# Two column halves for the output projection and first LayerNorm, three more loading slots, and a new order of two w_out loads

**Profiler page.** The page is one execution under the profiler, slowest core; times in us unless marked ns, Lnnn a source line. Parts: engine busy times, 40 slices in busy tenths (PEclk is TensorE's granted clock), DMA queues, the critical chain, the costliest instruction groups (busy, mean ns, idle before and its releaser), DMA issues.

```text
span 722.2 us, 5954 instructions; the slowest of 8 cores (715.1 to 722.2 us)
## 1 busy us (share of the span) xinstructions
PE 522.9 (72%) x2178; PEld 263.4 (36%) x2178; DVE 371.6 (51%) x674; ACT 141.4 (20%) x250; POOL 146.4 (20%) x152
## 2 busy tenths in 40 slices
PE   6989989999999999847755554455555655455555
PEld 6667746688478855313211111111111111111112
DVE  3676889887421005445574845744444344344444
ACT  4565452514522122200110100100000000000001
POOL 1001000011000001136233343333322233323301
PEclk9999999999999999987956656655666566756557
DMA  8998897659999789999999999999999999999993
GB/s 242 326 338 269 305 314 264 198 188 271 313 347 322 270 285 328 351 339 347 327 325 339 344 344 334 332 338 344 347 321 345 340 338 348 312 341 343 345 341 123
DMA packets 33517, 225.43 MB, mean 312 GB/s; under 512 B 3912, under 2 KB 4936, under 8 KB 7120
## 3 DMA queue, kind: packets, MB, share of 16 engines
q0 software_dynamic: 18432, 134.23, 54.6%
q1 hardware_dynamic: 12768, 84.15, 34.6%
q10 hardware_dynamic: 2288, 6.67, 3.7%
HBM read 224.49 MB, written 0.54 MB: 312 GB/s over the span
## 4 chain that ended last, share of the span: by engine, by line
DMA 48%; PE 34%; DVE 9%; issue 6%; ACT 1%; POOL 1%; POOLq 0%; SPq 0%; DVEq 0%; ACTq 0%
DMA raw<-peer_u,idx 41%; PE psum L870 7%; PE psum L896 6%; PE psum L847 6%; PE psum L834 5%; DMA raw<-weights 5%; PE psum L860 3%; DMA raw<-peer_v,idx 3%; PE psum L919 2%; PE psum L977 1%; PE psum L1102 1%; PE psum L987 1%; DVE junk L1411 1%; DVE conv_pr L1203 1%; DVE conv_y L1213 1%
## 5 line engine op out<-in xcount | busy, mean ns | idle before, releaser
L1102 PE MATMUL psum<-raw,spread 128*64 128x512 f32 x512 | 202.1, 935 | 161.0 <-DMA raw<-peer_v,idx 135.8
L1411 DVE SCALAR_TENSOR_TENSOR junk<-raw,x 128x2048 f32<-128x2048 f32 x64 | 146.6, 2291 | 175.3 <-DMA raw<-peer_u,idx 175.2
L1102 PEld LDWEIGHTS psum<-raw,spread 128*64 128x64 f32 x512 | 49.1, 188 | 312.4 <-DVE spread L1420 174.3
L508 POOL DMA_INDIRECT raw<-peer_u,idx x64 | 60.2, 940 | 249.3 <-DVE junk L1411 221.8
L1133 DVE TENSOR_TENSOR raw_low<-raw,hi 128x1024 fp32r<-128x1024 f32 x56 | 67.3, 1238 | 49.7 <-ACT hi L558 49.5
L811 ACT ACTIVATE gelu<-dots 128x1 f32<-128x1 f32 x64 | 12.5, 202 | 342.9 <-DVE junk L1411 342.8
L508 POOL DMA_INDIRECT raw<-peer_v,idx x64 | 68.4, 1069 | 19.5 <-issue 19.2
L558 ACT ACTIVATE hi<-raw 128x1024 fp32r<-128x1024 f32 x56 | 56.7, 1053 | 46.5 <-DMA raw<-weights 35.5
L834 PE MATMUL psum<-actT,hi 128*128 128x512 f32 x128 | 43.6, 425 | 8.1 <-DVE raw_low L1133 8.1
L483 POOL TENSOR_TENSOR bias_t<-bias_t,pars 128x512 f32<-128x512 f32 x8 | 10.2, 1275 | 173.2 <-DMA bias_t<-bias_rows 173.2
L847 PE MATMUL psum<-actT,hi 128*128 128x512 f32 x128 | 41.6, 406 | 0.9 <-DVE raw_low L1133 0.9
(11 more groups left out here) (180 smaller groups left out, 519.5 us busy)
## 6 DMA issues: line engine op xcount, KB each, us to landing
raw<-weights SPq DMA_DIRECT2D x71, 1024.0 KB, 15.1
raw<-x_loads SPq DMA_DIRECT2D x4, 1024.0 KB, 13.6
x_rest<-x_restT SPq DMA_DIRECT2D x3, 832.0 KB, 16.0
bias_t<-bias_rows ACTq DMA_DIRECT2D x16, 128.0 KB, 6.5
raw<-weights SPq DMA_DIRECT2D x2, 512.0 KB, 9.6
gb<-gb_second ACTq DMA_DIRECT2D x1, 1024.0 KB, 6.5
gb<-gb_first ACTq DMA_DIRECT2D x1, 1024.0 KB, 14.5
keysT<-keys_t ACTq DMA_DIRECT2D x1, 1024.0 KB, 11.7
```

The costliest lines, as they stand in the source:

```text
L508: nc.gpsimd.indirect_dma_start(row_buffer(slots[s]), None, table[0], bass.IndirectOffsetOnAxis(idx[:, j:j + 1], 0)).then_inc(arrived[s], 16)
L1102: last = nc.tensor.matmul(psum[h * OWN:(h + 1) * OWN, ACC[b], :], spread[:, j % SPREADS, :], row_buffer(v_slots[j % len(v_slots)])[:, (2 * ...
L1411: nc.vector.scalar_tensor_tensor(junk[:, j % 2, :], row_buffer(u_slots[s]), 1.0, x1[:, :], ALU.mult, ALU.mult, accum_out=dots[:, j:j + 1]) ...
```

**Old kernel.**

| | us |
|---|---|
| median of 3 runs | 723.83 |
| lowest and highest run | 723.82, 726.55 |
| the profiled execution's own time | 723.98 |
| its span, slowest core (core 4) | 722.2 |
| spans of cores 0 to 7 | 720.6, 717.2, 715.7, 720.8, 722.2, 717.3, 719.9, 715.1 |
| busy on core 4: TensorE, VectorE, GpSimd, ScalarE | 522.9, 371.6, 146.4, 141.4 |
| moved by DMA on core 4 | 225.43 MB |

**Computes.**

```python
proj = x @ w_in                                  # q | k | v | glu, D x 5120
attn = rms_norm(diff_attention(q, k, v)) * subln_g * (1 - lambda_init)   # 8 heads x 128
conv = silu(layer_norm(depthwise_conv31(glu)))                         # 1024 channels
mix  = concat([attn, conv]) @ w_out                                    # D x D
x    = layer_norm(alpha * x + mix) * ln1_g + ln1_b
q2   = x @ wq                                                          # D x D
e, g = top 16 of 128 x 128 product keys, for each of 8 heads, softmax
ffn  = sum over 8 x 16 experts of  g * gelu(x . u_table[e]) * v_table[e]
x    = layer_norm(alpha * x + ffn) * ln2_g + ln2_b
```

**Change tried.** Parts, by what they do:

- **w_out in two column halves.** An O or A unit is now one row tile (128 rows) of w_out and two column blocks, b and b + 2. Column half 0 is summed in partitions 0 to 63 and half 1 in partitions 64 to 127, in two banks. So the low half needs no copy and no add. Alpha times x is added by VectorE in `add_mix`, not by TensorE. LayerNorm runs on 128 partitions x 1024 columns, and its halves' moments are joined by two small matmuls (`join_first`). GpSimd and ScalarE no longer take part of the columns. x1 is then copied to the other half by three ScalarE copies in place of one.
- **Head norm.** `subln_g` is applied in the copy to `mixT`, and the root's table is loaded before the last V unit.
- **Slots.** 18 slots for all loads: the two that served only up to V now serve to the end, and slot 17 (over `pT_lo`) is new; slot 15 is free earlier. `x_own`, `gb1` and small tensors move elsewhere.
- **Order.** The loads O 12 and O 14 (and so the units O 12 to O 15) move ahead: behind the third and fourth X load, before the last six V loads. They stood behind the last V load.
- **Fillers.** 14 filler matmuls before the head transposes, 7 and 10 around `join_first`, 2 before the first W unit, in place of 24, 5 and 2.

```diff
-ROOMS = RAW_SLOTS + KEY_SLOTS + 6
-VALUE_ROOMS = 2
+LATE_KEY_SLOTS = 2
+ROOMS = RAW_SLOTS + KEY_SLOTS + 6 + LATE_KEY_SLOTS
-LOADS = ("KGGGGG" * 2 + "KGG" + "GQ" * 4 + "K" + "QQKQQKKK" + "O" * 5 + "XOXVVXVVXVVVVOO" + "A" * 8 + "W" * 16)
+LOADS = ("KGGGGG" * 2 + "KGG" + "GQ" * 4 + "K" + "QQKQQKKK" + "O" * 5 + "XOXVVXOVVXOVVVV" + "A" * 8 + "W" * 16)
+def query_tile(r):
+    return (0, 8, 4, 12)[r // 2] + r % 2 * UK
...
-           + [at("O", 0)] + [at("O", 3)] * 3 + [at("O", 7), at("V", KT - 1)] + [at("K", 14)] * VALUE_ROOMS)
+           + [at("O", 0)] + [at("O", 3)] * 3 + [at("O", 7)] + [at("K", 14)] * LATE_KEY_SLOTS + [at("X", 7)])
...
-        rooms = ROOMS + (VALUE_ROOMS if 2 * l + 1 <= at("V", KT - 1) else 0)
-        slots.append(min(range(rooms), key=lambda s: free[s]))
+        slots.append(min(range(ROOMS), key=lambda s: free[s]))
...
-            def gamma_beta():
...
             def head_squares():
+                nc.scalar.activation(ms[:, 0:1], rsum[:, 0:1], ACT.Sqrt).then_inc(ms_ok, 1)
+                act.wait_ge(ms_ok, 1)
                 act.wait_ge(unit_used, at("V", KT - 1) + 1)
...
-            def low_rows(cb):
-            def centre():
+            def first_deviation():
+                act.wait_ge(ln_square, 1)
+                nc.scalar.activation(ln_rstd[:, :], ln_var[:, :], ACT.Sqrt, bias=EPS).then_inc(ln_std, 1)
...
-            def rows_unit(u, part, cb, r):
+            def rows_unit(u, part, b, r):
+                for h in range(2):
+                    last = nc.tensor.matmul(psum[h * OWN:(h + 1) * OWN, ACC[b], :], mixT[:, (CT if part == 0 else 0) + r, :], w[:, h, :],
+                                            start=(part == 0 and r == 0), stop=(part == 1 and r == CT - 1))
+                last.then_inc(unit_used, 1)
-            def add_residual(banks):
+            def join_first():
+                pe.wait_ge(half_ok, 1)
+                pe.wait_ge(ln_mvs, 1)
+                for h in range(2):
+                    last = nc.tensor.matmul(psum[h * OWN:(h + 1) * OWN, LN_BANK, 0:2], half_sum, ln_mv[:, :], start=True, stop=True)
+                last.then_inc(ln_halves, 1)
...
-            then("V", 15, add_residual, range(0, 3))
-            then("O", 15, add_residual, range(3, 4))
-            then("O", 15, attn_transposes)
-            then("A", 15, keep_clock, 24, X1_BANKS[3])
+            then("V", 15, keep_clock, 14, X1_BANKS[3])
+            then("V", 15, attn_transposes)
+            then("A", 15, keep_clock, 7, X1_BANKS[3])
+            then("A", 15, join_first)
+            then("A", 15, keep_clock, 10, X1_BANKS[3])
             then("A", 15, x1_transposes, 0)
-            then("A", 15, keep_clock, 5, X1_BANKS[3])
-            then("A", 15, x1_transposes, 1)
-            then("W", 0, keep_clock, 2, X1_BANKS[3])
-            then("W", 0, x1_transposes, 2)
-            then("W", 1, x1_transposes, 3)
+            then("A", 15, keep_clock, 2, X1_BANKS[3])
+            then("W", 1, x1_transposes, 1)
...
+            def add_mix(b):
+                cols = x1[:, b * CB:(b + 1) * CB]
+                dve.wait_ge(unit_used, at("A", CT * b + CT - 1) + 1)
+                dve.wait_ge(own_in, 16)
+                nc.vector.scalar_tensor_tensor(cols, x1[:, HALF + b * CB:HALF + (b + 1) * CB], ALPHA, psum[:, ACC[b], :],
+                                               ALU.mult, ALU.add).then_inc(ln_in, 1)
+                dve.wait_ge(ln_in, b + 1)
+                nc.vector.bn_stats(ln_stats[:, b, :], cols).then_inc(ln_stat, 1)
```

More of the change, by code:

```diff
@@ L54 @@
 BV = OWN - 1 + T
-LN_DVE = 3
 HALF = D // 2
@@ L112 @@
 X1_BANKS = (6, 7, 0, 1)
+LN_BANK = 3
 QP_BANKS = (0, 1)
@@ L282, in layer @@
     keysT = place("keysT", [P, 2 * PH, NK], F32, PX + SLOT_BYTES)[0]
[L283 to L287, removed]
+    gb1 = place("gb1", [P, 2, HALF], F32, PT)[0]
+    junk = place("junk", [P, D], F32, PT)[0]
+    assert PT + 2 * SLOT_BYTES == PT_END
+    qpT, e_ = place("qpT", [P, 2, 4, OWN], F32, PX)[0::2]
     sc2, e_ = place("sc2", [P, 2, NK], F32, e_)[0::2]
@@ L336, in layer @@
         first_in = sem("first_in")
-        raw_in = [sem(f"raw_in{s}") for s in range(ROOMS + VALUE_ROOMS)]
+        raw_in = [sem(f"raw_in{s}") for s in range(ROOMS)]
         unit_hi = sem("unit_hi")
@@ L788, in _ @@
             then("V", 15, load_sub_keys)
[L789 to L794 removed]
+            then("V", 15, keep_attn)
+            then("W", 5, first_deviation)
+            for b in range(2):
+                then("W", 5, keep_x1T, b)
             for g in range(3):
@@ L1312, in first_norm @@
+                step.wait()
+                nc.vector.scalar_tensor_tensor(ln_var[:, :], ln_dev[:, :], ln_dev[:, :], var, ALU.mult, ALU.add).then_inc(ln_square, 1)
+                step(nc.vector.tensor_copy(ln_mean[:, :], mean))
                 dve.wait_ge(ln_std, 1)
-                nc.vector.reciprocal(ln_rstd[:, :], ln_rstd[:, :]).then_inc(ln_r, 1)
-                dve.wait_ge(ln_r, 1)
-                nc.vector.scalar_tensor_tensor(ln_shift[:, :], ln_mv[:, 0:1], -1.0, ln_rstd[:, :], ALU.mult, ALU.mult).then_inc(ln_r, 1)
+                step(nc.vector.reciprocal(ln_rstd[:, :], ln_rstd[:, :]))
@@ L1316, in first_norm @@
                 dve.wait_ge(gb1_in, 16)
-                for c in range(LN_DVE):
-                    scale_columns(c)
+                for b in range(2):
+                    cols = slice(b * CB, (b + 1) * CB)
+                    step.wait(b)
+                    step(nc.vector.scalar_tensor_tensor(x1[:, cols], x1[:, cols], ln_mean[:, :], gb1[:, 0, cols], ALU.subtract, ALU.mult))
+                    step.wait()
+                    nc.vector.scalar_tensor_tensor(x1[:, cols], x1[:, cols], ln_rstd[:, :], gb1[:, 1, cols], ALU.mult, ALU.add).then_inc(ln_y, 1)
@@ L1477, in _ @@
             then("X", 1, map_low, 7)
+            then("X", 1, halves_factor)
             then("V", 15, head_norm)
-            for cb in range(4):
-                then("A", 4 * cb + 3, add_mix, cb)
+            for b in range(2):
+                then("A", CT * b + CT - 1, add_mix, b)
             then("W", 2, first_norm)
@@ L1569, in weight_loads @@
         elif kind in "OA":
-            w, b, r = w_out, n // 4, n % 4 + (CT // UK if kind == "O" else 0)
-        elif kind == "W":
-            w = wq
+            b, r = divmod(n, CT)
+            tiles = [w_out[(kt + (CT if kind == "O" else 0)) * P:][:P, h * HALF + b * CB:][:, :CB] for kt in (r, r + 1) for h in range(2)]
+            loads.append(in_slot_order(np.concatenate(tiles)))
+            continue
         row, col = r * UK * P, col + b * CB
+        if kind == "W":
+            w, row = wq, query_tile(r) * P
         loads.append(in_slot_order(w[row:row + LK * P, col:col + CB]))
```

170 lines of the change are left out of this document (68 added, 102 removed).

**Predicted.** It took the kernel as staged, with DMA transfers binding from 262 us to the gathers' end. Filling the hole (-7.0 us) and the handover (+1.0) gave -6.0 us on 723.98: 718.0 us, range 715.0 to 722.0.

**After the run.** Change in run time: -0.43%.

| | before | changed |
|---|---|---|
| median | 723.91 us | 722.57 us |
| fastest and slowest of 33 runs | 722.53, 759.34 | 717.67, 755.14 |
| ratio, 95% interval | | 0.9957 [0.9942, 0.9973] |
| profiled execution's own time | 723.98 us | 720.06 us |
| its span, slowest core | 722.2 us (core 4) | 718.2 us (core 7) |

By the ratio the gain is 0.43%, 3.1 us; 718.0 us had been forecast, 0.8%. The interval excludes 1, and it excludes the forecast's 0.992 too. So the sign is right and about half of the gain is missing. The prediction had called a kernel faster only from a gain of 3.6 us on; the measured 3.1 us stay under that line, an outcome that it gave a chance of 0.13.

The account below looks back on a forecast made before the run.

Parts of the forecast that it names:

- The hole: DMA idle share from 230 to 262 us, 7.0 us on core 4, filled by earlier weight loads: 7.0 us gained.
- By bytes: Upper bound on the hole's gain: 2.8 MB missing from 226 to 276 us, 8.2 us; below 716.0 us, chance 0.08.
- The estimate of 713.8 us: Kernel time if the hole's missing bytes are counted at the skill's 358 GB/s: 3.65 MB, 10.2 us.
- The path: TensorE and norms from V to the first gather: 3.3 us shorter, first gather issued at 301.8 us.
- The handover: Where weights end and gathers begin: DMA engines rest 0 to 2.0 us, taken as 1.0 us lost.
- The rival without any rest: No cost where weights end and gathers begin: 717.0 us, chance 0.25.
- The A units take 13.95 us as before: Path step between V and W on core 4: A's time unchanged, 64 passes of the same shape.
- granted clock 1.0 from V to W: Sign expected in the changed kernel's profile: TensorE keeps its full clock from V to W.
- The narrower forecast: Time of the whole changed kernel between 717.2 and 719.5 us, chance 0.45.
- Slower rival: TensorE's clock falls to its lower level, 0.5, between V and W: 735.2 us, chance 0.05.
- its point of decision: The slower rival decides the time when data of the first gather come later than 312.0 us.
- v slots and removed work: In the gathers: two more v slots give nothing; x1's three copies and removed GpSimd steps cost nothing.

Follow-up runs that it names:

- the norm alone: The changed kernel with the old order of loads and each late load waiting as before; ratio 1.0000 to the kernel before, 722.67 us.
- the longer path: The changed kernel with 20 more filler matmuls before the first transposes of x1; ratio 1.0013 to the kernel before.
- the hole brought back: The changed kernel with each late weight load waiting again for the unit of before; ratio 1.0022 to the kernel before.
- the old order: The changed kernel with O 12 and O 14 loaded behind V again; ratios to the kernel before 0.9913 (second chip) and 0.9901 (third chip).

**Why the prediction was right, and where it missed.**

**The hole.** Right. Its loads came within 0.25 us of their forecast times, the share in it is 0.97 to 1.00, and the waits brought back undo the whole gain. All cores rest 0 to 1.1 us there. The mean span of eight cores is 712.9 us for the unedited kernel on the first chip and 718.3 for the kernel before beside it: 5.4 us less, for 6.0 forecast. The 6.0 started from the 7.0 us of core 4; in the mean of the eight cores the hole was 6.6 us and 0.3 are left of it.

**By bytes.** The bound of 8.2 us was not reached. The long stretches at full share show 322 to 346 GB/s a core after the change. The Trainium skill, "HBM Reference", section Specifications, has some 358 GB/s a core when both stream: single cores of the kernel before show as much (358 to 364 on cores 1, 2, 5 and 7 from 262 to 290 us), but with their neighbours at 329 to 338, so that a pair moves 692 to 696 together. The estimate of 713.8 us from that figure is below every median.

**The path.** Forecast 3.3 us shorter. Measured from V to the first gather: 37.9 us on cores 0 to 5, from 45.1 less 3.65 for the moved O units, 3.5 us shorter. Cores at 1.00 follow the forecast. What I had not said clearly is that this term alone is worth nothing (1.0000 for the norm alone) and comes to count only after the hole is filled. What it is worth there is argued from the longer path, 4.4 us for 4.0; new slots with the old norm weren't run.

**The handover.** Taken 1.0 us, measured 0.4 to 1.6 us on cores at 1.00. The 4.5 us between issue and data in the earlier trace rows were partly queueing, as chosen: in the profile of before the lag is 3.8 to 4.7 us on the eight cores, in that of after, with the weights nearly out, 1.8 to 3.1 us. But a gather doesn't wait for all weights queued ahead of it. From 310 to 312 us of the kernel before, core 4, its packets (q0) and those of weight loads issued at 282.6 us or before (q1) share the engines:

```profile
q0 software_dynamic: 40, 0.33, 53.1%
q1 hardware_dynamic: 44, 0.34, 44.4%
```

The rival without any rest, 717.0, didn't come. On core 0 of the third chip the gather issued at 305.88 finds the engines at share 0.04, and up to 308 not a byte moves, so at least 2.1 us pass on idle engines; with the packets at 308.8 it is 3. The Trainium skill, "DMA: Bandwidth & Descriptors", section Specifications, has the first byte of a GpSimd-issued transfer after about 1 us; the trace shows more, 1.8 to 3.1 us.

**The step that failed** is in the term of the path: "The A units take 13.95 us as before", with the sign "granted clock 1.0 from V to W" for every core, and core 4 as the last. The rival for this was one fall to the lower level, 735.2 us, with a chance of 0.05. What came is smaller and far more frequent: one pair of neighbouring cores at a granted clock of 0.81, between the two levels, from 260 or 275 us on. It adds 2.6 to 3.1 us to the path (cores 6 and 7 of the first profile) or 5.9 us (third chip), all after the weights' slack is used up. So the term of the handover, taken at 1.0 us of rest, measured 4 us on cores 6 and 7 and 7 to 8 us on cores 0 and 1 of the third chip, and the last core was core 7 or one of cores 0 and 1. A pair was behind in 28 of the 45 executions of the changed kernel, all comparisons taken together. The median without it is 716.2, 716.8 and 718.8 us in the three comparisons, with 718.0 forecast; with it 721.5 to 722.5. So the forecast is about the time of the kernel with all cores at 1.00, and the measured ratio is a mixture.

**The range.** It holds the measured time, 720.7 us by the ratio, but in part by luck. Its upper end, 722.0, stood for a path that doesn't get shorter, and the path did get shorter. The narrower forecast, 717.2 to 719.5, was missed.

**Slower rival.** Its lower level, 0.50, did not come between V and W with the fillers in place, and its 735.2 us neither. Core 0 of the third chip came to its point of decision, though: 7.4 us of rest spent the 7 us gained, and its execution took 722.9 us, as the kernel before (median 722.95 beside it).

**v slots and removed work.** The slots were right: 12 in place of 14 change nothing. The removed GpSimd steps and the new copies weren't run by themselves.

**What stays open.** Which property of the order brings a pair down isn't known. In three profiles the clock falls within the V units, ahead of the fillers, in two within the A units (one of them without fillers), with or without the hole, mostly on cores 0 and 1; in one profile of the kernel before it falls on cores 2 and 3, within the O units behind V. The two orders differ in what TensorE does before: the O units, 1.94 us each pair, stand between X and V instead of behind V. Nor may the order decide alone. With the new order a pair was behind in 1 of 11 executions with the hole brought back (where a low clock can be hidden), in 2 of 6 with the longer path, in 1 of 9 without fillers, and in none of 6 with 11 fillers in place of 14. That last kernel has the ratio of the old order, 0.9907, and did not run on a chip beside the unedited change, so three fillers fewer may do as much as the old order does. Of the two parts of the change the slots with the shorter norm gain 0.9 to 1.0%, and the moved O loads give up to half of it back where a pair falls behind.

**What to carry to other kernels.**

Count the slack behind a path before crediting or dismissing a shorter or longer path: here 4.6 us of path were worth nothing while the hole was open, each microsecond more cost its full length once it was filled, and 3 us less brought nothing again where the rest was already 0.5 us or less. A change that uses up such slack also makes the kernel pay more for what it partly hid before, here one pair of cores at a lower granted clock: 3 to 4 us of rest in the kernel before, 4 to 8 after. Look at the spans and the clock of all cores in several executions, not only at the slowest core of one profile, and try each part of a combined change by itself: the kernel with the old order of loads, ratio 0.9901 [0.9877, 0.9925], beats the kernel before and, beside it on one chip, the change.

**What the runs showed of the hardware.**

- A granted clock of 0.81 on both cores of a pair, from the same microsecond or the next, while TensorE works V, O or A units and the other six cores stay at 1.00. It held for 24 us or more. Matmuls of 128x512 last 698 ns in it and 592 ns at 1.00 (medians of 64 each, line 916, cores 0 and 2 on the third chip).
- The same 0.81 on more cores than a pair: on cores 0 to 3 from 299 or 300 us on (11 fillers), on cores 0, 1, 6 and 7 from 276 us on (no fillers), and on all eight at 324 us, in the gathers, in the first profile of the changed kernel.
- The first bytes of an indirect gather come 1.8 to 3.1 us after its issue when the weights' queue is empty or nearly so, and after 3.8 to 4.7 us when it is full (eight cores of the kernel before); then its packets and those of the weights share the engines about evenly.
- With all 16 DMA engines busy a core moves 322 to 364 GB/s over stretches of 28 to 30 us, two neighbours together at most 696, and 337 to 339 over the gathers from 340 to 700 us, the same with the hole filled as without (profiles of before and after, all cores).
